# Attention stage of a two-layer hybrid trunk: equal key pieces for both row halves, and grouped-query outputs normalised four heads at a time

## The chip, the core and the metric

The kernel runs on one core of one Trainium2 chip. The metric is the device time of one execution in microseconds. Its engines each run their own instruction queue and meet only through semaphores: PE (TensorE) multiplies matrices and transposes, DVE (VectorE) reduces and does elementwise work, ACT (ScalarE) computes exponentials and copies, POOL (GpSimd) does some elementwise work, and SP issues the DMA transfers.

## The reference, cut to what matters

The program runs two layers of a trunk over 640 tokens: 512 latent tokens in four tiles of 128, and one tile of 128 context tokens. Each layer has three token mixers side by side, a merge, and a feed-forward part. The change touches only the two mixers with softmax attention:

```python
def gqa_block(q, k, v):                     # 8 query heads of 64 in groups of 4, 2 key/value heads
    s = jnp.einsum('bqkgd,bskd->bkgqs', q, k).astype(jnp.float32) * (HEAD_DIM ** -0.5)
    p = jax.nn.softmax(s, axis=-1).astype(v.dtype)
    return jnp.einsum('bkgqs,bskd->bqkgd', p, v)

def diff_block(q, k, v, lam):               # 4 heads, two score maps each, values of 128
    s = jnp.einsum('bqhmd,bshmd->bhmqs', q, k).astype(jnp.float32) * (HEAD_DIM ** -0.5)
    p = jax.nn.softmax(s, axis=-1)
    p = p[:, :, 0] - lam * p[:, :, 1]
    return jnp.einsum('bhqs,bshe->bqhe', p.astype(v.dtype), v)
```

Latent queries see 640 keys: the 512 latent ones and 128 cached ones. Context queries see only the 128 context keys. The sum over values is linear, so the division by the softmax sum may be done on the weights before it or on the output behind it.

## The kernel before, in words

`attention()` is one stage of a layer, between barriers, and is called once for each of the two layers. It is written as 36 steps (`steps`). Each of the four latent query tiles has four pairs of a step `gqa` (two query heads) and a step `diff` (one head with its two maps), and then one shorter step for the context queries (`ctx gqa` in steps 8 and 17, `ctx diff` in steps 26 and 35).

A step of a pair always has two score maps of 128 queries by 640 keys. They are computed from two halves of the 128 partitions ("low" rows 0 to 63, "high" rows 64 to 127), whose products run side by side on PE. A step goes through all engines:

- PE writes the scores (L1299 to L1306) into three PSUM banks; two such sets alternate. The low map takes bank b and the first quarter of bank b+1, the high map the last quarter of b+1 and bank b+2. Both halves use b+1, so the last product of the high rows waits until the first product of the low rows is through (`tail_scored`, L1305).
- DVE takes the negative maxima of both maps (L1462). ACT writes exp with its sums into a buffer `e` (L1402, one instruction for each map).
- DVE weighs (`weigh`). In a step `gqa` it inverts each sum and scales each map (L1476, L1479). In a step `diff` it adds the second map, scaled, to the first, in two pieces because the maps keep their keys in a different order (L1492, L1494).
- PE transposes `e` in blocks of 128 columns (L1370), 10 blocks for `gqa` and 5 for `diff`, into chunks of one PSUM bank; two banks (6 and 7) alternate, so chunk c waits until chunk c-2 has been copied out (`freed(c - 2)`). The last chunk of a step also takes the product with the values of the step before (L1329 for `gqa`, L1333 for `diff`, L1339 and L1343 for the context).
- ACT or DVE copies each chunk to `eT` and the output to `rq` (L1418, L1422 on ACT, L1545, L1518 to L1525 on DVE). A `diff` chunk that carries a `gqa` output is copied by ACT.

The order on each engine is fixed by the loops over `i` at the end of each engine's block: PE does the chunks of step i-1 with the scores of step i+2 behind the first of them; DVE does `weigh(i)`, `maximum(i + 2)`, and then its chunks of step i-1; ACT does the exponentials of step i+1 with its chunks of step i-1 between and behind them. In layer 0 PE also has modulation products here (L429, L437).

An fp32 product is two passes on PE, so each of them shows two weight loads (PEld) and two matmuls in the trace.

Of the kernel before, what the change touches and what calls it, by code (L numbers as in the profile page):

```python
# [24 lines left out]
ACT = mybir.ActivationFunctionType  # L25
# [1149 lines left out]

KEYS = [[0, 1, 2, 3, TT], [TT, 0, 1, 2, 3]]


def attention(nc, m, d, L, nxt):
# [11 lines left out]
    o_blocks = {"gqa": 1, "diff": 1, "ctx gqa": 2, "ctx diff": 2}  # L1191
    parts_of = {"gqa": 2, "diff": 1, "ctx gqa": 1, "ctx diff": 1}
    pairs = 4 if more else 0
# [5 lines left out]

    def add_chunk(first, n, o, mod, by, turn=None):  # L1200
        c = len(chunks)
        chunks.append((first, n, o, mod, by, sum(x[4] == by for x in chunks) + 1, turn))
        of_step[-1].append(c)
# [37 lines left out]
    def bank(c):  # L1241
        return m.ps[:, 6 + c % 2, :]
# [4 lines left out]
    def both(s):  # L1247

        flat_set = score_set(s)
        return bass.AP(flat_set.tensor, flat_set.offset, [list(flat_set.ap[0]), [896, 2], [1, T]])  # L1250

# [9 lines left out]
    with m.block() as block:  # L1261
# [25 lines left out]
        def _(pe):  # L1287
            def scores(s):
# [5 lines left out]
                if qt < CTX:  # L1294
                    if kind == "gqa":
                        qb, pos, kb = j, POS[qt], ((8, 10), (10, 8))[j // 2]
                    else:
                        qb, pos, kb = 4 + j, qt, (j, j)
                    nc.tensor.matmul(m.ps[:, b + 1, 0:P], m.rq[low, qb, pos, :], m.kv[low, kb[0], TT, :],  # L1299
                                     start=True, stop=True).then_inc(m.sem("tail_scored"), 1)  # L1300
                    nc.tensor.matmul(m.ps[:, b + 2, :], m.rq[high, qb, pos, :],
                                     m.kv[high, kb[1], 0:4, :].rearrange("p t c -> p (t c)"), start=True, stop=True)
                    nc.tensor.matmul(m.ps[:, b, :], m.rq[low, qb, pos, :],
                                     m.kv[low, kb[0], 0:4, :].rearrange("p t c -> p (t c)"), start=True, stop=True)
                    pe.wait_ge(m.sem("tail_scored"), sum(x[1] < CTX for x in steps[:s + 1]))  # L1305
                    last = nc.tensor.matmul(m.ps[:, b + 1, 384:512], m.rq[high, qb, pos, :], m.kv[high, kb[1], TT, :],  # L1306
                                            start=True, stop=True)
                else:
# [10 lines left out]
            def values(s, out):  # L1319
# [5 lines left out]
                if kind == "gqa":  # L1325
                    v = slice(j // 2 * HD, (j // 2 + 1) * HD)
                    for n in range(5):
                        for half in range(2):
                            last = nc.tensor.matmul(out[half * HD:(half + 1) * HD, 0:P], m.kv[:, 9, KEYS[half][n], v],  # L1329
                                                    eT[:, 5 * half + n, :], start=(n == 0), stop=(n == 4))  # L1330
                elif kind == "diff":
                    for n in range(5):
                        last = nc.tensor.matmul(out[:, 0:P], eT[:, n, :], m.kv[:, 4 + j, KEYS[0][n], :],  # L1333
                                                start=(n == 0), stop=(n == 4))
# [22 lines left out]
            for i in range(S + 2):  # L1357
# [3 lines left out]
                for c in of_step[s] if i else ():  # L1361
                    first, n, o, mod, _, _, turn = chunks[c]
                    if c >= 2:
                        pe.wait_ge(*freed(c - 2))
                    if n:
                        parts = parts_of[kind_of[s]]
                        pe.wait_ge(m.sem("e_ready"), e_count[s] + min(parts, (first + n + 4) // 5))
                        for j in range(n):
# [26 lines left out]
        def _(act):  # L1395
# [14 lines left out]
            def copy(s, c):  # L1410
                first, n, o, mod, by, _, _ = chunks[c]
                if mod is not None:
# [3 lines left out]
                elif by == "act":  # L1416
                    act.wait_ge(m.sem("chunk_done"), done_of(c))
                    ins = nc.scalar.activation(m.eT[:, s % 2, first:first + n, :].rearrange("p t c -> p (t c)"),  # L1418
                                               bank(c)[:, 0:n * P], ACT.Copy)
                    if o is not None:  # L1420
                        _, qt, j = steps[o]
                        ins = nc.scalar.activation(m.rq[:, j, POS[qt], :], bank(c)[:, n * P:(n + 1) * P], ACT.Copy)  # L1422
                    ins.then_inc(m.sem("chunk_copied_act"), 1)

# [31 lines left out]
        def _(dve):  # L1456
# [11 lines left out]
            def weigh(s):  # L1468

                kind = kind_of[s]  # L1470
                a = m.a_st[:, s, :]
                e = m.e[:, s % 3, :]
                if kind == "gqa":
                    for half in range(2):
                        dve.wait_ge(m.sem("exp_done"), 2 * s + half + 1)
                        done = order.step(nc.vector.reciprocal(a[:, 4 + half:5 + half], a[:, 2 + half:3 + half]))  # L1476
                        dve.wait_ge(*done)
                        eh = e[:, half * T:(half + 1) * T]
                        nc.vector.tensor_scalar(eh, eh, a[:, 4 + half:5 + half], None, ALU.mult  # L1479
                                                ).then_inc(m.sem("e_ready"), 1)  # L1480
                    return done
                dve.wait_ge(m.sem("exp_done"), 2 * s + 2)
                if kind == "diff":
# [6 lines left out]

                    tail_, main = slice(T, T + P), slice(T + P, 2 * T)
# [37 lines left out]
            for i in range(S + 2):  # L1529
# [5 lines left out]
                for c in of_step[s] if i else ():  # L1535
                    first, n, o, mod, by, _, turn = chunks[c]
# [1885 lines left out]
```

## Time and profile before

| what | value |
|---|---|
| median of 3 runs (lowest, highest) | 2390.71 us (2385.99, 2391.0) |
| profiled execution, its own time | 2387.86 us |
| its span in the profile | 2386.1 us |
| attention of layer 0, first score to first matmul of the next stage | 322.6 to 461.2 us |
| attention of layer 1, the same | 1497.6 to 1631.2 us |
| PE, PEld, DVE, ACT busy over the whole span | 97%, 90%, 63%, 45% |

The page gives busy time by engine for the whole program. What a change in one stage is worth is read in that stage, so the rows below come from the two stretches above. PE shows matmuls and PEld the weight loads that overlap them. A timeline row begins with its start and its length in us; what stands in square brackets is the idle time of that engine just before, and the instruction that ended it.

### The profile page before, as it was taken

What the parts mean: (1) busy time and instruction counts of PE and PEld (TensorE: products, weight loads), DVE (VectorE), ACT (ScalarE), POOL (GpSimd) and SP (SyncE); (2) the same over time, 40 slices, a digit from 0 to 9 for tenths busy, and PEclk for the clock granted to TensorE, in tenths of its full rate; (3) what the DMA queues carried; (4) which work ended last, traced back from release to release, by engine and by line L of the source; (5) the groups of instructions that cost most, each with busy time, mean ns of one, the idle gap of its engine ahead of it and who ended that gap; (6) DMA issues with size and microseconds to landing.
All of it is one profiled execution on the core that took longest, in us unless ns stands there. A gap on an engine that the chain in (4) does not pass through costs nothing. (4 is left out here: it accounts for less than half of the span.)

```text
span 2386.1 us, 40526 instructions
## 1 busy us (share of the span) xinstructions
PE 2310.7 (97%) x16311; PEld 2139.7 (90%) x16311; DVE 1495.4 (63%) x2403; ACT 1065.7 (45%) x2121; POOL 194.7 (8%) x160
## 2 busy tenths in 40 slices
PE   7999999899999999999999999999999999999999
PEld 5877877799999999999997777778999999999998
DVE  5335568677664865747643565787676658467473
ACT  5433357644442642524346333674444345344252
POOL 1330000100003000000215200010000110000000
PEclk9999999999999999999999999999999999999999
DMA  9225440122225223232231163102222432323222
GB/s 299 96 68 172 143 152 28 45 80 80 75 94 159 63 79 88 81 98 68 93 125 53 51 199 120 33 1 71 80 80 80 159 81 73 105 62 98 65 73 84
DMA packets 246666, 224.01 MB, mean 94 GB/s; under 512 B 6945, under 2 KB 232305, under 8 KB 245969
## 3 DMA queue, kind: packets, MB, share of 16 engines
q1 hardware_dynamic: 242528, 219.25, 29.7%
q8 instruction: 131, 2.15, 0.4%
q0 software_dynamic: 480, 0.66, 0.3%
q10 hardware_dynamic: 3472, 1.52, 0.2%
q14 instruction: 55, 0.44, 0.1%
HBM read 211.70 MB, written 9.70 MB: 93 GB/s over the span
## 5 line engine op out<-in xcount | busy, mean ns | idle before, releaser
L2352 ACT ACTIVATE ring_high<-raw 128x512 fp32r<-128x512 f32 (+1 forms) x278 | 158.1, 609 | 250.0 <-PE ps L2706 150.4
L2492 DVE TENSOR_TENSOR ring_low<-raw,ring_high 128x512 fp32r<-128x512 f32 (+1 forms) x278 | 204.5, 761 | 69.3 <-ACT ring_high L2352 65.1
L2771 PE MATMUL ps<-hH,ring_low 128*128 128x320 f32 x640 | 197.9, 309 | 0.3
L2771 PE MATMUL ps<-hH,ring_high 128*128 128x320 f32 x640 | 197.8, 309 | 0.0
L2771 PE MATMUL ps<-hL,ring_high 128*128 128x320 f32 x640 | 197.8, 309 | 0.0
L1564 DVE SCALAR_TENSOR_TENSOR xT<-ps,mod,xT 128x512 f32<-128x512 f32 (+1 forms) x128 | 64.0, 545 | 193.4 <-PE ps L2706 193.4
L359 PE MATMUL ps<-wH,hL 128*128 128x512 f32 (+1 forms) x460 | 176.5, 384 | 5.2 <-DVE wL L871 2.6
L359 PE MATMUL ps<-wH,hH 128*128 128x512 f32 (+1 forms) x460 | 171.0, 372 | 0.0
L2706 PE MATMUL ps<-gH,ring_low 128*128 128x320 f32 x704 | 160.9, 310 | 0.3 <-DVE xT L1564 0.3
L2706 PE MATMUL ps<-gL,ring_high 128*128 128x320 f32 x704 | 160.4, 309 | 0.0
L2706 PE MATMUL ps<-gH,ring_high 128*128 128x320 f32 x704 | 160.3, 309 | 0.0
L2771 PE MATMUL ps<-t_high,ring_low 128*128 128x320 f32 x480 | 148.5, 309 | 1.8 <-ACT f_p L2396 1.8
L2771 PE MATMUL ps<-t_high,ring_high 128*128 128x320 f32 x480 | 148.3, 309 | 0.0
L2771 PE MATMUL ps<-t_low,ring_high 128*128 128x320 f32 x480 | 148.3, 309 | 0.0
L359 PE MATMUL ps<-wL,hH 128*128 128x512 f32 (+1 forms) x400 | 147.5, 369 | 0.0
L1462 DVE TENSOR_REDUCE a_st<-ps 128x2 f32<-128x1280 f32 x64 | 95.1, 1489 | 44.3 <-PE ps L1306 43.4
L2771 PEld LDWEIGHTS ps<-hH,ring_low 128*128 128x128 f32 x640 | 120.1, 188 | 0.7 <-issue 0.7
L2771 PEld LDWEIGHTS ps<-hL,ring_high 128*128 128x128 f32 x640 | 120.1, 188 | 0.0
L2771 PEld LDWEIGHTS ps<-hH,ring_high 128*128 128x128 f32 x640 | 120.1, 188 | 0.0
L2706 PEld LDWEIGHTS ps<-gH,ring_low 128*128 128x128 f32 x704 | 117.5, 188 | 0.5 <-DVE xT L1564 0.5
L2706 PEld LDWEIGHTS ps<-gH,ring_high 128*128 128x128 f32 x704 | 117.8, 188 | 0.0
L2706 PEld LDWEIGHTS ps<-gL,ring_high 128*128 128x128 f32 x704 | 117.7, 188 | 0.0
(384 smaller groups left out, 6194.8 us busy)
## 6 DMA issues: line engine op xcount, KB each, us to landing
raw<-in_w_in SPq DMA_DIRECT2D x56, 1024.0 KB, 5.4
raw<-in_w_ffn_in SPq DMA_DIRECT2D x88, 512.0 KB, 5.2
gmod<-in_w_mod SPq DMA_DIRECT2D x24, 1024.0 KB, 8.6
raw<-in_w_ffn_out SPq DMA_DIRECT2D x16, 1024.0 KB, 5.1
b_raw<-in_w_branch SPq DMA_DIRECT2D x22, 512.0 KB, 4.4
head_w<-in_w_mod SPq DMA_DIRECT2D x8, 1024.0 KB, 12.4
modw<-in_w_mod SPq DMA_DIRECT2D x8, 1024.0 KB, 7.6
raw<-in_w_out SPq DMA_DIRECT2D x8, 1024.0 KB, 5.8
```

The source lines that it names most:

```text
L359: last = nc.tensor.matmul(m.ps[:, bank, 0:cols], tok(a[:, k0 + k, :], tt), w[:, k, :], start=(k0 + k == 0 and q == 0), stop=(k0 + k == KT ...
L1462: ins = nc.vector.tensor_reduce(m.a_st[:, s, 0:2], both(s), AX.X, ALU.max, negate=True)
L1564: ins = nc.vector.scalar_tensor_tensor(out=seg, in0=src[c], scalar=g, in1=seg, op0=ALU.mult, op1=ALU.add)
L2352: nc.scalar.activation(ring_block(m.ring_high, b, src.shape[1], src.shape[2]), src, ACT.Copy).then_inc(m.sem("w_high"), 1)
L2492: nc.vector.tensor_tensor(ring_block(m.ring_low, b, nk, cols), src, ring_block(m.ring_high, b, nk, cols).bitcast(F32), ALU.subtract).then_ ...
L2706: last = nc.tensor.matmul(m.ps[:, bank + h, 0:HALF], w[:, kk, :], a[:, k, h * HALF:(h + 1) * HALF], start=(k == 0 and q == 0), stop=(k == ...
L2771: last = nc.tensor.matmul(m.ps[:, plan.banks[n, 0][BANK[what]], 0:HALF], w[:, k, :], a[:, k, :], start=(first and k == 0 and q == 0), stop ...
```

## The change

Three things change in `attention()`, and their copies and waits follow.

1. Scores. Each half's 640 keys are taken in three pieces of 256, 128 and 256 keys (last, cached, first) instead of 512 and 128, and both halves keep them in the same order. Six products replace four. The shared bank b+1 now holds the last 256 keys of the low map and the first 256 of the high map, and the last product of the high rows waits for the product of the low rows with the last keys (`middle_scored`).
2. Weights of `gqa`. DVE no longer scales them; it only inverts both sums in one instruction. PE transposes `e` as soon as `exp` is through. At the end of each query tile a new chunk (`inv`) multiplies the inverted sums of its four heads, each spread over 64 columns, with the identity, so that they stand along the free axis in PSUM; DVE then multiplies the four outputs in `rq` by them in one instruction.
3. `diff`. The maps have one order of keys, so one instruction of 640 columns replaces the two of 512 and 128. The `diff` chunk with a `gqa` output is copied by DVE, no longer by ACT.

```diff
-KEYS = [[0, 1, 2, 3, TT], [TT, 0, 1, 2, 3]]
+KEYS = [0, 1, TT, 2, 3]
...
-        add_chunk(first, n - first, o, None, "act" if kind == "diff" and s and kind_of[s - 1] == "gqa" else "dve")
+        add_chunk(first, n - first, o, None, "dve")
+        if kind in ("ctx gqa", "ctx diff"):
+            add_chunk(0, 0, None, None, "dve", inv=s // 9)
...
-                    nc.tensor.matmul(m.ps[:, b + 1, 0:P], m.rq[low, qb, pos, :], m.kv[low, kb[0], TT, :],
-                                     start=True, stop=True).then_inc(m.sem("tail_scored"), 1)
...
-                    pe.wait_ge(m.sem("tail_scored"), sum(x[1] < CTX for x in steps[:s + 1]))
...
+                    last_keys, cached, first_keys = slice(2, 4), slice(TT, TT + 1), slice(0, 2)
...
+                    keys(low, kb[0], last_keys, b + 1, 0).then_inc(m.sem("middle_scored"), 1)
+                    keys(high, kb[1], last_keys, b + 2, P)
+                    keys(low, kb[0], cached, b, 3 * P)
+                    keys(high, kb[1], cached, b + 2, 0)
+                    keys(low, kb[0], first_keys, b, P)
+                    pe.wait_ge(m.sem("middle_scored"), sum(x[1] < CTX for x in steps[:s + 1]))
+                    last = keys(high, kb[1], first_keys, b + 1, 2 * P)
...
-                        pe.wait_ge(m.sem("e_ready"), e_count[s] + min(parts, (first + n + 4) // 5))
+                        if kind_of[s] == "gqa":
+                            pe.wait_ge(m.sem("exp_done"), 2 * s + (first + n + 4) // 5)
+                        else:
+                            pe.wait_ge(m.sem("e_ready"), e_count[s] + 1)
...
+                    if inv is not None:
+                        pe.wait_ge(m.sem("sums_inverted"), 4 * inv + 4)
+                        for j in range(4):
+                            for half in range(2):
+                                last = nc.tensor.matmul(bank(c)[half * HD:(half + 1) * HD, j * P:(j + 1) * P],
+                                                        m.a_st[:, 9 * inv + 2 * j, 4 + half:5 + half].broadcast_to([P, HD]),
+                                                        m.cst[:, K_ID:K_ID + P], start=True, stop=True)
...
-                        nc.vector.tensor_scalar(eh, eh, a[:, 4 + half:5 + half], None, ALU.mult
-                                                ).then_inc(m.sem("e_ready"), 1)
...
+                    nc.vector.reciprocal(a[:, 4:6], a[:, 2:4]).then_inc(m.sem("sums_inverted"), 1)
...
-                    nc.vector.scalar_tensor_tensor(out=e[:, 0:512], in0=e[:, main], scalar=a[:, 6:7], in1=e[:, 0:512],
-                                                   op0=ALU.mult, op1=ALU.add)
-                    nc.vector.scalar_tensor_tensor(out=e[:, 512:T], in0=e[:, tail_], scalar=a[:, 6:7], in1=e[:, 512:T],
+                    nc.vector.scalar_tensor_tensor(out=e[:, 0:T], in0=e[:, T:2 * T], scalar=a[:, 6:7], in1=e[:, 0:T],
...
+                        if inv is not None:
+                            dve.wait_ge(*freed(o_chunk[9 * inv + 6]))
+                            o4 = m.rq[:, 0:4, POS[inv], :]
+                            ins = nc.vector.tensor_tensor(o4, o4, bank(c).rearrange("p (j c) -> p j c", j=4), ALU.mult)
```

On PE, the scores of one step in the first query tile of layer 0, before, with the chunk behind them (`set1_8` is `tail_scored`, `set1_10` is `exp_done`, `set1_11` is `e_ready`, `set1_13` the copies by ACT):

```order
L1299 MATMUL ps<-kv,rq 128x128 [waits set1_10]
L1301 MATMUL ps<-kv,rq 128x512
L1303 MATMUL ps<-kv,rq 128x512
L1306 MATMUL ps<-kv,rq 128x128 [waits set1_8]
L1370 MATMUL ps<-cst,e 128x128 [waits set1_11,set1_13]
L1370 MATMUL ps<-cst,e 128x128 x3
L1370 MATMUL ps<-cst,e 128x128 [waits set1_11,set1_13]
```

The same place in the change (`set1_8` is now `middle_scored`, `set1_13` is `e_ready`, `set1_12` and `set1_14` are the copies by ACT and DVE):

```order
L1305 MATMUL ps<-kv,rq 128x256 [waits set1_10]
L1305 MATMUL ps<-kv,rq 128x256
L1305 MATMUL ps<-kv,rq 128x128 x2
L1305 MATMUL ps<-kv,rq 128x256
L1305 MATMUL ps<-kv,rq 128x256 [waits set1_8]
L1380 MATMUL ps<-cst,e 128x128 [waits set1_10,set1_14]
L1380 MATMUL ps<-cst,e 128x128 x3
L1380 MATMUL ps<-cst,e 128x128 [waits set1_10,set1_12]
L1380 MATMUL ps<-cst,e 128x128
```

Four products have become six, the waiting one has grown from 128 to 256 columns, and the transposes of a `gqa` step wait for `exp_done` instead of `e_ready`.

On PE, the end of the first query tile of layer 0, before (scores of step 11, values of step 7, first chunk of step 9):

```order
L1299 MATMUL ps<-kv,rq 128x128 [waits set1_10]
L1301 MATMUL ps<-kv,rq 128x512
L1303 MATMUL ps<-kv,rq 128x512
L1306 MATMUL ps<-kv,rq 128x128 [waits set1_8]
L1333 MATMUL ps<-kv,eT 128x128 [waits set1_13]
L1333 MATMUL ps<-kv,eT 128x128 x4
L1370 MATMUL ps<-cst,e 128x128 [waits set1_11,set1_13]
L1370 MATMUL ps<-cst,e 128x128 x3
```

In the change the eight new products (L1388) stand between the values and the next step's transposes (`set1_15` is `sums_inverted`):

```order
L1305 MATMUL ps<-kv,rq 128x128 x2
L1305 MATMUL ps<-kv,rq 128x256
L1305 MATMUL ps<-kv,rq 128x256 [waits set1_8]
L1341 MATMUL ps<-kv,eT 128x128 [waits set1_14,set1_12]
L1341 MATMUL ps<-kv,eT 128x128 x4
L1388 MATMUL ps<-cst,a_st 64x128 [waits set1_15,set1_12]
L1388 MATMUL ps<-cst,a_st 64x128 x7
L1380 MATMUL ps<-cst,e 128x128 [waits set1_10,set1_14]
L1380 MATMUL ps<-cst,e 128x128 x3
```

The first transposes of the next step (L1380) are queued behind them and wait for `set1_14`, DVE's copy of the chunk before.

On DVE, one pair of steps of layer 0, before (`set1_9` is `scores`, `set1_10` is `exp_done`, `set1_12` is `chunk_done`, `set1_19` orders DVE's own work):

```order
L1545 COPY eT<-ps 128x256 [waits set1_12]
L1520 TENSOR_SCALAR rq<-ps,a_st 128x128
L1476 RECIPROCAL a_st<-a_st 128x1 [waits set1_10]
L1479 TENSOR_SCALAR e<-e,a_st 128x640 [waits set1_19]
L1476 RECIPROCAL a_st<-a_st 128x1 [waits set1_10]
L1479 TENSOR_SCALAR e<-e,a_st 128x640 [waits set1_19]
L1462 TENSOR_REDUCE a_st<-ps 128x2 [waits set1_9]
L1484 RECIPROCAL a_st<-a_st 128x2 [waits set1_10]
L1486 SCALAR_TENSOR_TENSOR a_st<-a_st,nlam 128x1 [waits set1_19]
L1492 SCALAR_TENSOR_TENSOR e<-e,a_st 128x512 [waits set1_19]
L1494 SCALAR_TENSOR_TENSOR e<-e,a_st 128x128
```

The same pair in the change (`chunk_done` is now `set1_11`, DVE's own order `set1_20`):

```order
L1553 COPY eT<-ps 128x256 [waits set1_11]
L1524 TENSOR_SCALAR rq<-ps,a_st 128x128
L1488 RECIPROCAL a_st<-a_st 128x2 [waits set1_10]
L1475 TENSOR_REDUCE a_st<-ps 128x2 [waits set1_9]
L1553 COPY eT<-ps 128x128 [waits set1_11]
L1522 COPY rq<-ps 128x128
L1491 RECIPROCAL a_st<-a_st 128x2 [waits set1_10]
L1493 SCALAR_TENSOR_TENSOR a_st<-a_st,nlam 128x1 [waits set1_20]
L1498 SCALAR_TENSOR_TENSOR e<-e,a_st 128x640 [waits set1_20]
```

The two scalings (L1479) are gone, the two additions are one (L1498), and two copies that ACT had (L1553 of 128 columns, L1522) are queued between the maximum and the `diff` step's inverse.

## Rows read from the trace of the kernel before

**Rows 1.** Windows, busy time: both attention stages, and a quarter of layer 1's.

```profile
core 0: us, PE busy (x) PEld busy (x) DVE busy (x) ACT busy (x) POOL busy (x), PEclk, DMA share, GB/s
322.56:461.23 138.67, 130.01 (x1180) 99.61 (x1180) 111.62 (x225) 100.06 (x288) 13.58 (x20) 1.00 0.19 60
1497.61:1631.20 133.59, 123.13 (x1044) 95.98 (x1044) 109.96 (x217) 98.32 (x284) 12.24 (x20) 0.99 0.05 16
1528.36:1558.40 30.04, 30.04 (x266) 23.79 (x265) 26.61 (x53) 23.74 (x71) 2.68 (x4) 1.00 0.01 1
```

**Rows 2.** Timeline of PE and its weight loads, one pair of steps, layer 1.

```profile
1543.03 0.37 PE L1299 MATMUL ps<-kv,rq 64*128 64x128 f32 x1
...
1543.25 0.27 PE L1299 MATMUL ps<-kv,rq 64*128 64x128 f32 x1
...
1543.57 0.59 PE L1301 MATMUL ps<-kv,rq 64*128 64x512 f32 x1
1543.57 0.19 PEld L1306 LDWEIGHTS ps<-kv,rq 64*128 64x128 f32 x1
...
1544.00 0.38 PE L1306 MATMUL ps<-kv,rq 64*128 64x128 f32 x2
...
1544.31 0.87 PE L1370 MATMUL ps<-cst,e 128*128 128x128 f32 x6
...
1545.02 1.28 PE L1333 MATMUL ps<-kv,eT 128*128 128x128 f32 x10
...
1547.95 0.33 PE L1370 MATMUL ps<-cst,e 128*128 128x128 f32 x1
...
1548.21 1.31 PE L1329 MATMUL ps<-eT,kv 128*64 128x128 f32 x20
...
1549.45 0.66 PE L1370 MATMUL ps<-cst,e 128*128 128x128 f32 x4
```

**Rows 3.** Timeline of DVE in the same pair.

```profile
1544.43 1.49 DVE L1462 TENSOR_REDUCE a_st<-ps 128x2 f32<-128x1280 f32 x1 [0.38 <-PE ps L1306]
1546.34 0.42 DVE L1545 COPY eT<-ps 128x256 f32<-128x256 f32 x1 [0.42 <-PE ps L1333]
```

**Rows 4.** Groups by line, each shape apart, in 1528.36:1558.40: DVE's pieces.

```profile
L1479 DVE TENSOR_SCALAR e<-e,a_st 128x640 f32<-128x640 f32 x8 | 4.4, 553 | 0.3
...
L1492 DVE SCALAR_TENSOR_TENSOR e<-e,a_st 128x512 f32<-128x512 f32 x4 | 3.0, 752 | 0.1
...
L1494 DVE SCALAR_TENSOR_TENSOR e<-e,a_st 128x128 f32<-128x128 f32 x4 | 1.8, 446 | 0.0
...
L1502 DVE TENSOR_TENSOR e<-e,a_q 128x512 f32<-128x512 f32 x1 | 0.7, 691 | 0.0
```

**Rows 5.** Timeline of the weight loads: third score step of layer 1.

```profile
1502.27 0.28 PEld L1299 LDWEIGHTS ps<-kv,rq 64*128 64x128 f32 x1 [2.39 <-ACT e L1402]
```

**Rows 6.** Timeline behind the third context step (step 26), layer 0.

```profile
427.06 0.66 PE L1370 MATMUL ps<-cst,e 128*128 128x128 f32 x4
427.18 1.49 DVE L1462 TENSOR_REDUCE a_st<-ps 128x2 f32<-128x1280 f32 x1 [1.96 <-PE ps L1306]
...
429.32 0.66 PE L1370 MATMUL ps<-cst,e 128*128 128x128 f32 x4 [0.32 <-DVE rq L1520]
...
431.40 0.66 PE L1370 MATMUL ps<-cst,e 128*128 128x128 f32 x4 [0.38 <-ACT eT L1418]
```

**Rows 7.** Timeline at the end of layer 0's stage.

```profile
454.93 1.35 PE L1333 MATMUL ps<-kv,eT 128*128 128x128 f32 x10 [0.27 <-ACT rq L1422]
...
456.93 2.28 DVE L328 TENSOR_TENSOR wL<-raw,wH 128x2048 fp32r<-128x2048 f32 x1
...
459.12 0.42 DVE L1525 TENSOR_TENSOR rq<-ps,a_q 128x256 f32<-128x256 f32 x1
```

**Rows 8.** Waits of PE in layer 1's stage: total us, times, longest.

```profile
PE ps L1370 <- ACT eT L1418: 3.3, 6, 0.9
PE ps L1299 <- ACT e L1402: 2.2, 1, 2.2
```

More of the change, by code:

```diff
@@ L1191, in attention @@
     o_blocks = {"gqa": 1, "diff": 1, "ctx gqa": 2, "ctx diff": 2}
-    parts_of = {"gqa": 2, "diff": 1, "ctx gqa": 1, "ctx diff": 1}
+    parts_of = {"gqa": 0, "diff": 1, "ctx gqa": 1, "ctx diff": 1}
     pairs = 4 if more else 0
@@ L1198, in attention, with add_chunk @@
     chunks, of_step = [], []
-    def add_chunk(first, n, o, mod, by, turn=None):
+    def add_chunk(first, n, o, mod, by, turn=None, inv=None):
         c = len(chunks)
-        chunks.append((first, n, o, mod, by, sum(x[4] == by for x in chunks) + 1, turn))
+        chunks.append((first, n, o, mod, by, sum(x[4] == by for x in chunks) + 1, turn, inv))
         of_step[-1].append(c)
@@ L1249, in both @@
         flat_set = score_set(s)
-        return bass.AP(flat_set.tensor, flat_set.offset, [list(flat_set.ap[0]), [896, 2], [1, T]])
+        return bass.AP(flat_set.tensor, flat_set.offset + P, [list(flat_set.ap[0]), [T, 2], [1, T]])
     def quad(s):
@@ L1298, in scores, with keys @@
                         qb, pos, kb = 4 + j, qt, (j, j)
-                    nc.tensor.matmul(m.ps[:, b + 1, 0:P], m.rq[low, qb, pos, :], m.kv[low, kb[0], TT, :],
-                                     start=True, stop=True).then_inc(m.sem("tail_scored"), 1)
[L1301 to L1304, printed above, removed]
-                    pe.wait_ge(m.sem("tail_scored"), sum(x[1] < CTX for x in steps[:s + 1]))
-                    last = nc.tensor.matmul(m.ps[:, b + 1, 384:512], m.rq[high, qb, pos, :], m.kv[high, kb[1], TT, :],
-                                            start=True, stop=True)
+                    last_keys, cached, first_keys = slice(2, 4), slice(TT, TT + 1), slice(0, 2)
+                    def keys(rows, block, tiles, bank_, at):
+                        n = (tiles.stop - tiles.start) * P
+                        return nc.tensor.matmul(m.ps[:, bank_, at:at + n], m.rq[rows, qb, pos, :],
+                                                m.kv[rows, block, tiles, :].rearrange("p t c -> p (t c)"),
+                                                start=True, stop=True)
+                    keys(low, kb[0], last_keys, b + 1, 0).then_inc(m.sem("middle_scored"), 1)
[5 more added lines that the diff above has]
+                    last = keys(high, kb[1], first_keys, b + 1, 2 * P)
                 else:
@@ L1328, in values @@
                         for half in range(2):
-                            last = nc.tensor.matmul(out[half * HD:(half + 1) * HD, 0:P], m.kv[:, 9, KEYS[half][n], v],
+                            last = nc.tensor.matmul(out[half * HD:(half + 1) * HD, 0:P], m.kv[:, 9, KEYS[n], v],
                                                     eT[:, 5 * half + n, :], start=(n == 0), stop=(n == 4))
@@ L1332, in values @@
                     for n in range(5):
-                        last = nc.tensor.matmul(out[:, 0:P], eT[:, n, :], m.kv[:, 4 + j, KEYS[0][n], :],
+                        last = nc.tensor.matmul(out[:, 0:P], eT[:, n, :], m.kv[:, 4 + j, KEYS[n], :],
                                                 start=(n == 0), stop=(n == 4))
@@ L1361, in _ @@
                 for c in of_step[s] if i else ():
-                    first, n, o, mod, _, _, turn = chunks[c]
+                    first, n, o, mod, _, _, turn, inv = chunks[c]
                     if c >= 2:
@@ L1365, in _ @@
                     if n:
-                        parts = parts_of[kind_of[s]]
-                        pe.wait_ge(m.sem("e_ready"), e_count[s] + min(parts, (first + n + 4) // 5))
+                        if kind_of[s] == "gqa":
+                            pe.wait_ge(m.sem("exp_done"), 2 * s + (first + n + 4) // 5)
+                        else:
+                            pe.wait_ge(m.sem("e_ready"), e_count[s] + 1)
                         for j in range(n):
@@ L1410, in copy @@
             def copy(s, c):
-                first, n, o, mod, by, _, _ = chunks[c]
+                first, n, o, mod, by = chunks[c][:5]
                 if mod is not None:
@@ L1417, in copy @@
                     act.wait_ge(m.sem("chunk_done"), done_of(c))
[L1418 to L1423, printed above, removed]
+                    nc.scalar.activation(m.eT[:, s % 2, first:first + n, :].rearrange("p t c -> p (t c)"),
+                                         bank(c)[:, 0:n * P], ACT.Copy).then_inc(m.sem("chunk_copied_act"), 1)
             def square(s):
@@ L1472, in weigh @@
                 e = m.e[:, s % 3, :]
+                dve.wait_ge(m.sem("exp_done"), 2 * s + 2)
                 if kind == "gqa":
[L1474 to L1478, printed above, removed]
-                        nc.vector.tensor_scalar(eh, eh, a[:, 4 + half:5 + half], None, ALU.mult
-                                                ).then_inc(m.sem("e_ready"), 1)
-                    return done
-                dve.wait_ge(m.sem("exp_done"), 2 * s + 2)
+                    nc.vector.reciprocal(a[:, 4:6], a[:, 2:4]).then_inc(m.sem("sums_inverted"), 1)
+                    return
                 if kind == "diff":
@@ L1535, in _ @@
                 for c in of_step[s] if i else ():
-                    first, n, o, mod, by, _, turn = chunks[c]
+                    first, n, o, mod, by, _, turn, inv = chunks[c]
                     if by == "dve":
                         dve.wait_ge(m.sem("chunk_done"), done_of(c))
+                        if inv is not None:
+                            dve.wait_ge(*freed(o_chunk[9 * inv + 6]))
+                            o4 = m.rq[:, 0:4, POS[inv], :]
+                            ins = nc.vector.tensor_tensor(o4, o4, bank(c).rearrange("p (j c) -> p j c", j=4), ALU.mult)
                         if turn is not None:
```

1 line of the change is left out of this document (removed).

## The prediction

> **What bounds the kernel now.** I read the windows of the two attention stages first, because nothing else is touched. They last 138.67 and 133.59 us, together 11% of the span, and all that the change can give or cost lies there [rows 1]. Then I cut one quarter out of layer 1's stage, four pairs of steps and one context step. There PE has work in flight for 30.04 of 30.04 us, DVE for 26.61, ACT for 23.74 [rows 1]. A busy PE need not be a PE at its limit, so the timeline of one pair comes next. On PE each item starts where the one before lets it: the scores begin at 1543.03, the six transposes at 1544.31, the ten passes of the values at 1545.02, and so on without a gap that another engine ends [rows 2]. DVE, in contrast, stands idle twice in the pair, 0.38 us until PE's last score product and 0.42 us until PE's values [rows 3]. So PE sets the pace inside the stage, and DVE and ACT follow. PE waits for others only at the edges: in layer 1 it waits 2.2 us for the first exponentials, and 3.3 us in six places for a copy by ACT [rows 8].
>
> That decides how the change is to be priced: what PE issues more counts in full, what DVE and ACT issue less counts only where PE waits for them.
>
> **What DVE and ACT lose and gain.** For each pair DVE drops two scalings of 0.553 us and, for 0.752 + 0.446 us, gets one addition; 640 columns at the slope of those two rows are some 0.85 us, so it saves 0.35 there [rows 4]. It takes over two copies of 128 columns from PSUM; 256 cost 0.42 [rows 3], so they are put at 0.3 each. That is 1.11 + 0.35 - 0.6 = 0.86 us less for a pair, 27 us of DVE time in 32 pairs. I cost all of it at zero inside the pairs: PE's work, which is no shorter, covers it. The two copies also sit well. They are queued behind a maximum of 1.49 us that starts when the scores end, and PE's single transpose and values (1547.95 to 1549.45, 1.50 us) take as long [rows 2, 3], so DVE is free when the values are. Behind the copies waits the `diff` step's addition, then the next maximum; 0.6 us of copies are paid out of the two scalings that stood before. The bounds for this item are zero and, if every wait of PE for ACT's copies went in both stages, about -4 us. I take -1.2, a third of layer 1's 3.3 us [rows 8], because the late copies there stem from engines that now have slack.
>
> **Scores, 64 steps.** The columns are the same. Before, each half streams 128 + 512 columns in two passes. The first pass starts at 1543.03 and the second at 1543.25, so 0.11 us pass before the first weights are in, since two passes of 128 columns are otherwise 0.11 us apart (two last 0.38, one 0.27) [rows 2]. A pass of 512 takes 0.43 (1543.57 to 1544.00), one of 256 half that. The waiting product's weights are loaded at 1543.57, the very time when the pass before it starts on these rows and makes room, so its wait costs nothing today: what it waits for, the second pass of L1299, ends at 1543.52.
>
> In the change the product that is waited for has 256 columns. Its second pass starts 0.11 + 0.21 = 0.32 after the step's start and lasts 0.38 (between 0.27 for 128 and 0.59 for 512 columns), so it ends at 0.70, and a semaphore is seen 0.05 later (the last score product ends at 1544.38, DVE starts at 1544.43 [rows 2, 3]). The weights of the last product could go in when the second pass of the cached keys starts, at 0.11 + 0.43 + 0.11 = 0.65. They go in at 0.75 or 0.76, so the high rows finish 0.11 us late, and the transposes behind, which use all rows, with them. 64 x 0.11 = 7.0 us. The bounds are zero, if the wait holds only the matmul and not its weights, and twice that, 14 us, if the late load shows whole (0.19 [rows 2]). I take 0.11 because the nearest row has a weight load held by such a wait: at 1502.27 the load starts only when the exponential has released its PSUM bank, though its operands had been there from the start [rows 5].
>
> [...]
>
> **The inverted sums, eight chunks.** Each has 8 products of two passes, in two column halves side by side like L1329: 8 x 0.107 = 0.86 us. L1329's twenty passes show what surrounds them: from 1548.21 to the next transposes at 1549.45 are 1.24 us, 0.17 more than ten times 0.107; and the one transpose ahead takes 0.26 until 1548.21, 0.15 more than its 0.107 [rows 2]. So a chunk between values and transposes costs 0.86 + 0.15 + 0.17 = 1.18 us. In steps 8 and 17 nothing hides it: 4 x 1.18 = 4.7 us (3.4 if the gaps went, 6.1 if PE also waited 0.35 for DVE's multiplication, 0.69 long by [rows 4]).
>
> Behind step 26 it does more. Today PE does the next step's first transposes at 427.06, then scores, then waits at 429.32 for DVE's copy of the `ctx diff` chunk, which is queued behind the maximum of 427.18 [rows 6]. Two banks alternate, and the new chunk takes one of them, so now the first transposes wait for that copy. They and the scores, 429.32 - 427.06 - 0.32 = 1.94 us of work that used to go ahead of it, come behind it. A wait of 0.38 at 431.40 goes [rows 6]. 2 x 1.56 = 3.1 us (1 to 4).
>
> At the end of the stage PE is idle anyway and the chunk is covered, but DVE's multiplication is not. In layer 0 the values at 454.93 end at 456.28; the chunk's passes and their end take until 457.29, the multiplication until 458.0, and the conversion of 2.28 us (L328) that started at 456.93 comes behind it, with the last output behind that [rows 7]: 1.1 us. In layer 1 the conversion ran earlier; 0.2 for the last product. Together 1.3 us (0.5 to 2).
>
> **The sum.** 7.0 + 4.7 + 3.1 + 1.3 - 1.2 = 14.9 us. On the profiled execution's 2387.86 that makes 2402.8, on the median of the runs, 2.9 us higher, 2405.6. I say 2404.
>
> **Rivals.**
> The wait is not late. Then the 7.0 us go and 7.9 stay: 2396 to 2399. For it speaks that today's load comes only 0.05 us after what it waits for; against it [rows 5]. If PE's waits shrink by the full 4 us as well, 5 are left, and the bound of no change is near.
>
> DVE is the bound, and the kernel gets faster. DVE is busy 89% of the quarter. If its queue made the 30.04 us, 32 pairs would be 0.86 us shorter each, and the eight multiplications would give back 5.5: -22 us, 2366 to 2369. It decides if a pair's PE work stretches to fill the time, so that a shorter DVE chain lets scores start earlier. Against it stand both idle pieces of DVE, ended by PE [rows 3].
>
> [...]
>
> The new wait costs double. With 14 us for the scores and the upper ends of the chunks the sum is 24 us or more: 2412 to 2416.
>
> **How the numbers follow.** Forecast 0.60 (own range 2397 to 2411), wait not late 0.22, DVE the bound 0.07, double 0.11. A measurement of this kernel can tell about 0.2%, 4.8 us, from no change. The forecast and the double case are slower; of the second case I put half under 0.2%, since the runs before spread over 5 us: slower 0.82, same 0.11, faster 0.07. The range leaves out the fast case and the worst ends: 2392 to 2414.
>
> **What would show it.** The quarter of layer 1 should be about 0.9 us longer from the scores (eight steps) and 1.18 from its chunk, with PE still filled; the load for the last product some 0.1 us later in the step; DVE's share down from 89% to under 80%, its idle time still ended by PE; the first transposes after step 26 waiting for DVE by about 1 us; the conversion at the end of layer 0's stage 1.1 us later. I am wrong if PE shows waits for DVE or ACT in the pairs that went, if the quarter is shorter than 30.04 us, or if the last product's load is as early as before.

## The result and the profile after

The changed kernel takes 2395.98 us in the median of nine runs (2392.3 to 2398.99), the kernel before 2390.17 beside it: 1.0029 times as long (95% interval 1.0021 to 1.0038). Run again later, eight runs gave 2397.27 against 2389.85, again 1.0029 (1.0019 to 1.0039). The change makes the kernel slower by 5.8 us in the one comparison and 7.4 in the other. I had said 2404, with an own range of the likeliest case from 2397: the direction holds, and the size was too large.

The first view after is the one that the prediction began with, the windows of both attention stages and of the same quarter of layer 1 [rows 1], here with the busy time of PE, PEld, DVE, ACT and POOL, then the granted clock.

```profile
323.40:469.06 145.66, 137.16 (x1372) 106.78 (x1373) 100.48 (x197) 95.61 (x256) 9.19 (x20) 1.00 0.18 58
1503.89:1640.88 136.99, 129.79 (x1236) 103.06 (x1237) 99.44 (x189) 94.07 (x252) 9.95 (x20) 0.99 0.05 15
1534.59:1566.61 32.02, 32.02 (x315) 25.58 (x313) 24.02 (x46) 22.82 (x62) 1.83 (x4) 1.00 0.01 1
```

The stages are 7.0 and 3.4 us longer, 10.4 together. The quarter is 32.02 instead of 30.04 us: 1.98 more, where 0.9 for eight score steps and 1.18 for a chunk had been added up. PE still has work in flight for all of it, and DVE's share fell from 89% to 75%.

PE's timeline of one pair, beside [rows 2]:

```profile
1550.84 1.45 PE L1305 MATMUL ps<-kv,rq 64*128 64x256 f32 x12
1552.22 0.87 PE L1380 MATMUL ps<-cst,e 128*128 128x128 f32 x6
1552.93 1.28 PE L1341 MATMUL ps<-kv,eT 128*128 128x128 f32 x10
1554.04 0.60 PE L1380 MATMUL ps<-cst,e 128*128 128x128 f32 x4
```

From the scores to the transposes are 1.38 us; before they were 1.28 (1543.03 to 1544.31). Everything else in the pair is as long as it was. The weight loads at the end of the same score step, in three rows that begin later each time (a row counts all loads from its start to the end of the step):

```profile
1551.48 0.40 PEld L1305 LDWEIGHTS ps<-kv,rq 64*128 64x128 f32 x4
...
1551.59 0.29 PEld L1305 LDWEIGHTS ps<-kv,rq 64*128 64x128 f32 x3
...
1551.70 0.19 PEld L1305 LDWEIGHTS ps<-kv,rq 64*128 64x128 f32 x1
```

Both halves load twice for their last product. The low rows load at 1551.48 and 1551.59, 0.11 apart. The high rows, which wait, load at 1551.59 and 1551.70: 0.75 and 0.86 us after the step's start, 0.11 later than the low rows. PE's last two passes of this step, in two rows:

```profile
1551.81 0.47 PE L1305 MATMUL ps<-kv,rq 64*128 64x256 f32 x2
...
1551.91 0.38 PE L1305 MATMUL ps<-kv,rq 64*128 64x256 f32 x1
```

The low rows have the same three products and no wait; their last pass starts at 1551.81, that of the high rows at 1551.91. These 0.10 us are what the step is longer.

DVE in this pair, beside [rows 3]; the brackets are its idle time and what ended it:

```profile
1552.32 1.49 DVE L1475 TENSOR_REDUCE a_st<-ps 128x2 f32<-128x1280 f32 x1 [0.22 <-PE ps L1305]
...
1554.24 0.42 DVE L1553 COPY eT<-ps 128x256 f32<-128x256 f32 x1 [0.43 <-PE ps L1341]
...
1556.06 1.49 DVE L1475 TENSOR_REDUCE a_st<-ps 128x2 f32<-128x1280 f32 x1 [1.06 <-PE ps L1305]
```

All three waits are for PE, and where the scalings stood it now waits 1.06 us. Its pieces in the quarter, grouped by line with each shape apart (busy us, mean ns), beside [rows 4]:

```profile
L1498 DVE SCALAR_TENSOR_TENSOR e<-e,a_st 128x640 f32<-128x640 f32 x4 | 3.5, 885 | 0.1
...
L1553 DVE COPY eT<-ps 128x128 f32<-128x128 f32 x4 | 1.2, 292 | 0.9 <-PE ps L1337 0.8
L1522 DVE COPY rq<-ps 128x128 f32<-128x128 f32 x4 | 1.1, 280 | 0.0
...
L1546 DVE TENSOR_TENSOR rq<-rq,ps 128x512 f32<-128x512 f32 x1 | 0.7, 687 | 0.6 <-PE ps L1388 0.6
```

A chunk of inverted sums inside layer 1, on PE:

```profile
1541.08 1.38 PE L1341 MATMUL ps<-kv,eT 128*128 128x128 f32 x10
1542.39 1.09 PE L1388 MATMUL ps<-cst,a_st 128*64 128x128 f32 x16
1543.42 0.66 PE L1380 MATMUL ps<-cst,e 128*128 128x128 f32 x4
```

Its sixteen passes take 1.03 us until the next transposes begin, and nothing lies beside them on PE. Behind step 26 of layer 0, beside [rows 6], all engines:

```profile
431.49 1.45 PE L1305 MATMUL ps<-kv,rq 64*128 64x256 f32 x12
...
432.87 1.09 PE L1388 MATMUL ps<-cst,a_st 128*64 128x128 f32 x16
432.98 1.49 DVE L1475 TENSOR_REDUCE a_st<-ps 128x2 f32<-128x1280 f32 x1 [2.85 <-PE ps L1305]
434.39 0.41 DVE L1553 COPY eT<-ps 128x256 f32<-128x256 f32 x1
434.72 0.34 DVE L1524 TENSOR_SCALAR rq<-ps,a_st 128x128 f32<-128x128 f32 x1
...
435.12 0.66 PE L1380 MATMUL ps<-cst,e 128*128 128x128 f32 x4 [1.15 <-DVE rq L1524]
```

The first transposes wait 1.15 us for the copy of the chunk before, which stands behind DVE's maximum. At the end of layer 0, beside [rows 7]:

```profile
461.69 1.35 PE L1341 MATMUL ps<-kv,eT 128*128 128x128 f32 x10 [0.31 <-DVE rq L1522]
...
464.11 0.69 DVE L1546 TENSOR_TENSOR rq<-rq,ps 128x512 f32<-128x512 f32 x1 [0.35 <-PE ps L1388]
...
464.72 2.28 DVE L328 TENSOR_TENSOR wL<-raw,wH 128x2048 fp32r<-128x2048 f32 x1
466.92 0.42 DVE L1529 TENSOR_TENSOR rq<-ps,a_q 128x256 f32<-128x256 f32 x1
```

The conversion starts 3.03 us behind the start of the values; before it was 2.00. And PE's waits in layer 1, beside [rows 8] (total us, times, longest):

```profile
PE ps L1305 <- ACT e L1419: 2.2, 1, 2.2
PE ps L1380 <- DVE rq L1524: 1.5, 2, 1.2
...
PE ps L1380 <- ACT eT L1435: 0.7, 2, 0.5
```

The waits for ACT's copies fell from 3.3 to 0.7 us.

### The profile page after: what moved, and what is told of

Read it like the earlier page. It is cut to its first block and busy times, and to the rows that moved or that the text cites. A ratio compares the mean times of both kernels' runs of the same rounds, so it can differ in the third digit from the quotient of the medians.

```text
span 2394.2 us, 41190 instructions
## 1 busy us (share of the span) xinstructions
PE 2324.0 (97%) x16695; PEld 2153.0 (90%) x16695; DVE 1472.7 (62%) x2347; ACT 1057.0 (44%) x2057; POOL 187.7 (8%) x160
## 5 line engine op out<-in xcount | busy, mean ns | idle before, releaser
L1419 ACT ACTIVATE e<-ps,a_st 128x640 f32<-128x640 f32 x128 | 101.5, 794 | 53.9 <-DVE a_st L1475 38.0
```

Of the source, the lines that this page charges most:

```text
L1419: ins = nc.scalar.activation(m.e[:, s % 3, half * T:(half + 1) * T], both(s)[:, half, :], ACT.Exp, bias=m.a_st[:, s, half:half + 1], accum ...
```

## Experiments

The table gathers all runs. The stages are both windows (first score to first matmul of the next stage) of one profile; before is 272.26 us. The last column is the mean granted clock over a kernel's runs.

| kernel | stages, us | against before | the same at full clock | median, us | ratio (95%) | clock |
|---|---|---|---|---|---|---|
| changed | 282.65 | +10.4 | +11.1 | 2395.98 | 1.0029 (1.0021 to 1.0038) | 0.9929 |
| changed, again | 282.65 | +10.4 | +11.1 | 2397.27 | 1.0029 (1.0019 to 1.0039) | 0.9924 |
| scores only | 276.30 | +4.0 | +5.2 | 2394.19 | 1.0019 (1.0010 to 1.0028) | 0.9922 |
| old scores | 276.67 | +4.4 | +5.6 | 2391.98 | 1.0011 (1.0002 to 1.0020) | 0.9925 |
| no inverse | 273.75 | +1.5 | +2.6 | 2391.93 | 1.0011 (1.0002 to 1.0020) | 0.9914 |
| early wait | 277.27 | +5.0 | +6.2 | 2396.29 | 1.0030 (1.0019 to 1.0041) | 0.9919 |
| later wait | 295.90 | +23.6 | +24.0 | 2412.19 | 1.0097 (1.0083 to 1.0111) | 0.9920 |
| relief only | 268.92 | -3.3 | -2.7 | 2387.70 | 0.9991 (0.9982 to 0.9999) | 0.9915 |
| moved | 275.68 | +3.4 | +4.6 | 2390.28 | 0.9998 (0.9989 to 1.0007) | 0.9935 |
| before, early wait | 272.14 | -0.1 | +0.6 | 2386.97 | 0.9992 (0.9984 to 1.0001) | 0.9920 |
| spread padding | 280.12 | +7.9 | +6.3 | 2397.18 | 1.0032 (1.0020 to 1.0045) | 0.9916 |
| lump padding | 278.90 | +6.6 | +7.0 | 2397.51 | 1.0035 (1.0024 to 1.0046) | 0.9914 |

The column at full clock takes out what half clock (a granted clock of 0.50, the lowest in windows of 2 us of any of these profiles; the changed kernel shows it from 1510 to 1512 us) costs in the stages. It is read from the first scores to those of step 4, here in layer 0 and layer 1 of before and in layer 1 of the changed kernel:

```profile
322.59:333.42 10.83, 9.12 (x78) 6.01 (x79) 8.83 (x15) 7.87 (x17) 0.00 (x0) 1.00 0.95 307
1497.64:1509.62 11.98, 8.86 (x47) 6.07 (x47) 8.83 (x15) 7.59 (x16) 0.00 (x0) 0.86 0.52 161
1503.89:1515.35 11.46, 8.80 (x63) 6.49 (x63) 7.54 (x10) 7.49 (x16) 0.00 (x0) 0.85 0.55 167
```

Both layers take the same time for this to 0.01 us where neither has half clock there (10.83 and 10.83 in old scores). So half clock costs 11.98 - 10.83 = 1.15 us in the stages of before and 11.46 - 10.99 = 0.47 in those of the changed kernel. The same reading gives 0.47 for *relief only*, 0.45 for *before, early wait*, 0.79 for *later wait* and *lump padding*, and 1.14 for *spread padding*, which loses 1.59 more in layer 0, between the scores of steps 4 and 5. In layer 1 the clock falls within 2 us of the end of PE's wait of 2.2 us for the first exponentials (in before the wait ends at 1502.27 us, and from 1502 to 1504 us the granted clock is 0.56); the kernels without half clock there have the same wait.

**The parts apart.** Three kernels split the change. *Scores only* is before with the new score pieces, the one key order and the single addition:

```diff
-KEYS = [[0, 1, 2, 3, TT], [TT, 0, 1, 2, 3]]
+KEYS = [0, 1, TT, 2, 3]
...
+                    keys(low, kb[0], last_keys, b + 1, 0).then_inc(m.sem("middle_scored"), 1)
...
+                    last = keys(high, kb[1], first_keys, b + 1, 2 * P)
```

> The kernel before with the new score pieces, one order of keys and the single addition of 640 columns; grouped-query weights are still scaled by DVE and the copies stay on ACT. Theory (PE sets the pace, and the last score product's weights are loaded late because of the longer product it waits for): every one of the 64 score steps takes 1.38 us from its first product to the transposes instead of 1.28, both attention stages are about 3.2 us longer, the program +5 to +7 us. Rival (the scores' cost is hidden, and the change is slower only through the inverse chunks): score steps longer in the trace but the program within 2 us of before.

*Old scores* is the changed kernel with these lines taken back.

> The change with the old scores (512 and 128 columns, two orders of keys, two additions), but with unscaled weights, the inverse chunks and the copies on DVE. Theory: score steps 1.28 us; inverse chunks cost 1.18 us in steps 8 and 17 and about 1.6 behind step 26, the end of layer 0 1.1 us; waits of PE for copies in the stages go by 4 to 5 us; the program 0 to +4 us against before, and about 6.4 us under the change. Rival (inverse chunks carry the whole loss): +6 us or more against before.

*No inverse* is the changed kernel without its chunks of inverted sums:

```diff
-        if kind in ("ctx gqa", "ctx diff"):
-            add_chunk(0, 0, None, None, "dve", inv=s // 9)
```

> The change without the inverse chunks: the latent grouped-query outputs are left undivided by their softmax sums (eight chunks of PE and eight multiplications of DVE are left out). Theory: scores +6.4 us, less the 4 to 5 us of PE waits that the relief of DVE and ACT takes away; the waits for DVE behind step 26 fall from 1.15 us to about 0.3; the program 0 to +3 us against before, and 5 to 8 us under the change. Rival (the relief is worth no more than the 1.2 us of the forecast): +5 us or more against before.

Measured: +4.7, +2.5 and +2.4 us in time, and +5.2, +5.6 and +2.6 in the stages at full clock. The chunks are the larger part: taking them out shortens the stages of the changed kernel by 8.4 us, taking out the score pieces by 5.5. Scores only came just under its +5 to +7. Old scores and no inverse lie in their ranges against before, but in time each is only 4 us under the changed kernel's first median and 5.3 under its second, where I had said about 6.4 and 5 to 8.

**The wait among the scores.** *Early wait* cuts the pieces so that the product that is waited for has 128 columns, as before, with five products, one order of keys and nothing else changed:

```diff
-                    keys(low, kb[0], last_keys, b + 1, 0).then_inc(m.sem("middle_scored"), 1)
-                    keys(high, kb[1], last_keys, b + 2, P)
...
+                    keys(low, kb[0], cached, b + 1, 0).then_inc(m.sem("tail_scored"), 1)
+                    keys(high, kb[1], slice(1, 4), b + 2, 0)
+                    keys(low, kb[0], first_four, b, 0)
+                    keys(high, kb[1], cached, b + 2, 3 * P)
...
+                    last = keys(high, kb[1], slice(0, 1), b + 1, 3 * P)
```

> The change with another cut of the scores that keeps one order of keys: low rows 128 (cached, shared bank) and 512; high rows 384, 128 and last 128 in the shared bank, so that the product waited for is short again and far ahead. Theory: the load for the last product is back in its natural place, score steps take 1.28 us again with five products, the program is 6 to 7 us under the change, that is 0 to +2 us against before. Rival (more products, or the single order of keys as such, make the step longer): score steps stay at 1.35 us or more and the program within 2 us of the change.

*Later wait* keeps all six products and waits for the low rows' second one:

```diff
-                    keys(low, kb[0], last_keys, b + 1, 0).then_inc(m.sem("middle_scored"), 1)
+                    keys(low, kb[0], last_keys, b + 1, 0)
...
-                    keys(low, kb[0], cached, b, 3 * P)
+                    keys(low, kb[0], cached, b, 3 * P).then_inc(m.sem("middle_scored"), 1)
```

> The changed kernel with one wait moved: the last score product of the high rows waits for the low rows' second product (128 cached keys) instead of their first one. Products and columns are the same six. My theory: the lateness of the wait makes the score step long, so 64 steps grow from 1.38 us (scores to transposes) to about 1.49, the two stages from 282.7 to about 289 us, and the time from 2396 to 2400-2404. Rival: six products instead of four make the step long, whatever the wait: step 1.38 us, stages 282.7, time 2395-2397.

PE's timeline of one score step, early wait:

```profile
1544.31 1.36 PE L1305 MATMUL ps<-kv,rq 64*128 64x128 f32 x10
1545.60 0.66 PE L1379 MATMUL ps<-cst,e 128*128 128x128 f32 x4
```

and later wait:

```profile
1563.65 1.67 PE L1305 MATMUL ps<-kv,rq 64*128 64x256 f32 x12
1565.25 0.87 PE L1380 MATMUL ps<-cst,e 128*128 128x128 f32 x6
```

The step lasts 1.29 us with the early wait, 1.38 in the changed kernel and 1.60 with the later one, at the same columns. The same six products take 1.38 or 1.60 by the place of the wait alone. That by itself leaves room for a price of six products; the low rows of the changed kernel, 0.10 us ahead of the high rows with three products of their own, close it, and the rival (six products are long in themselves) is out. The later wait cost twice what I expected: 13.2 us in the stages, 0.21 a step, and 16 in time. Its held weight load shows the size:

```profile
1564.62 0.18 PEld L1305 LDWEIGHTS ps<-kv,rq 64*128 64x128 f32 x1
```

It goes in 0.97 us after the step's start instead of 0.75, and the step is longer by the same 0.22. The early wait's time is a miss: its stages are some 5 us shorter than the changed kernel's, its median is the same. Both intervals reach over 2 us to each side, and the clock (0.9919 against 0.9929 and 0.9924) takes 1.2 to 2.4 us of it back. In the profiled executions, 2396.30 and 2395.98 us, the 5.4 us that its stages are shorter are lost outside them, where the code is the same (2117.2 us against 2111.5). I hold the length of the steps for shown and the gain in time for not shown.

*Before, early wait* puts this cut and the single addition into the kernel before, on the lines of the diff above.

> The kernel before with equal key order for both row halves and the single addition, cut so that the product that is waited for has 128 columns as before (low rows 128 + 512, high rows 384 + 128 + 128). Theory: the lateness of the wait is the price of equal key order, not the order itself: steps of 1.29 us (scores to transposes), stages 271.5 to 273 us, time 2389-2391. Rival: one product more for the high rows costs as much: 1.38 us, stages 276, time 2393-2395.

Steps of 1.29 us and stages of 272.14, as the theory said: one key order by itself costs 0.01 us a step, 0.6 us in the stages at full clock. The time came 2 us under my range; it is 0.08% under before with an interval that reaches 1.0001, so it is no faster version that can be told from before.

**What DVE and ACT give back.** *Relief only* takes out of the changed kernel both what PE does more in the scores (and with it the single addition) and the chunks:

```diff
-        if kind in ("ctx gqa", "ctx diff"):
-            add_chunk(0, 0, None, None, "dve", inv=s // 9)
...
-KEYS = [0, 1, TT, 2, 3]
+KEYS = [[0, 1, 2, 3, TT], [TT, 0, 1, 2, 3]]
```

> The changed kernel with the score pieces of before and without the eight chunks of inverted sums (the grouped-query latent outputs stay undivided, so that part of the computation is left out). What is left is what DVE and ACT lose and gain. Theory from the traces of the changed kernel: about 3 us of PE's waits go, most of them in layer 1, so the stages last about 269 us against 272.3 and the time is 2386-2388. Rival, the term as forecast (-1.2): stages 271, time 2388-2390. Second rival, DVE is the bound: pairs shorter than 7.01 us, time under 2372.

Its windows, and PE's waits for ACT's copies in layer 0 and layer 1:

```profile
324.09:462.18 138.09, 129.96 (x1180) 99.71 (x1181) 99.77 (x209) 95.22 (x256) 10.70 (x20) 1.00 0.19 61
1498.31:1629.14 130.83, 122.82 (x1045) 96.05 (x1045) 98.63 (x201) 93.49 (x252) 9.80 (x20) 0.99 0.05 16
```

```profile
PE ps L1372 <- ACT eT L1427: 2.1, 5, 0.8
PE ps L1372 <- ACT eT L1427: 1.4, 5, 0.5
```

In layer 0 of before the row was

```profile
PE ps L1370 <- ACT eT L1418: 2.7, 5, 0.8
```

The stages are 3.3 us shorter, 2.7 at full clock, and the time 2.4 us; stages and time came as the theory said. That is what 23 us less work on DVE (221.6 to 198.4 in the two stages) and 10 less on ACT are worth. They go where PE waited for copies: between the scores of step 5 and of step 28 no step of either layer is shorter than before. In layer 1, 1.6 us go between the scores of step 32 and of step 35, and in both layers 0.5 behind those. The pair stays at 7.01 us (3.37 and 3.64 between score starts), so the rival that DVE is the bound is out. Scores only and no inverse differ by nearly the same relief, and neither has half clock at the start of layer 1's stage: 2.6 us.

**The chunks in another place.** *Moved* has the old scores, and each chunk stands in the next quarter's first step:

```diff
-        if kind in ("ctx gqa", "ctx diff"):
-            add_chunk(0, 0, None, None, "dve", inv=s // 9)
...
+        if s % 9 == 0 and s:
+            add_chunk(0, 0, None, None, "dve", inv=s // 9 - 1)
```

> The changed kernel with the score pieces of before and the chunks of inverted sums moved: each stands in front of the last chunk of the first step of the next quarter, the last one behind the last output, so none stands behind step 26. Theory: the score term (6.4 us) and the term of step 26 (2.2 us) go, the chunks still cost 1.17 us each and DVE's and ACT's relief (-3.3 us) stays: stages 272 to 275 us against 272.3 before, time 2389-2392, no difference from before that can be told. Rival: the chunk only moves the late copy, and the first transposes of another step wait for it: stages 277 or more, as with the chunks in their old place, time 2392 or more.

The stages came to 275.68, just over my range: I had let step 26's term go and forgotten that its chunk of 1.2 us then stands in a pair, six chunks in place of four. The time cannot be told from before. At full clock they are 4.6 us above before: six chunks of 1.17 less 2.7 of relief are 4.3. At these prices I expect no place for the chunks to make a faster kernel, but only these two were tried.

**Does time in the stages come out of the program?** Two kernels repeat transposes in the kernel before; the first is

```diff
-                        for j in range(n):
+                        for j in [*range(n)] + [n - 1] * (o is not None):
```

> The kernel before with one transpose repeated in each step (same input, same output, 128 columns, 0.107 us): 64 to 72 of them, +6.9 to +7.7 us of PE work in the two stages, nothing else changed. It asks whether time added in the stages comes out in full in the time of the whole program. If it does: 2396-2398, the mean granted clock as before (0.9918). If added time moves the stretches of half clock elsewhere in the program: 2392-2395 at a mean clock of about 0.993, as the changed kernel showed.

and the second repeats one of them 32 times in step 12 of each stage.

> The kernel before with 32 repeated transposes in one place of each stage (thirteenth step): +3.4 us of PE work in each, +6.9 together. If added time comes out in full: 2395-2397 at a mean clock of 0.9918. If it moves the stretches of half clock: off from that by 2 to 4 us, and not as the spread padding does, with the mean clock off by 0.001.

> The changed kernel once more, unchanged. Its stages last 10.4 us longer than those of before, its time came out 5.8 us longer, and its mean granted clock in nine runs was 0.9929 against 0.9918. If the clock of those nine runs was the luck of few runs: 2398-2400 now at a mean clock near 0.992, stages again 282.7. If it belongs to the kernel: 2395-2397 at 0.993.

The paddings lengthened the stages by 6.3 and 7.0 us at full clock and the time by 7.0 and 7.4: in full, the second just above its range. The changed kernel, run again, has the same stages to 0.01 us, and its time grew by 7.4 at a clock of 0.9924, 5.8 before at 0.9929. Neither answer that I had written fits: the clock lies between. Over its 17 runs 0.9927 against 0.9918 of before is 2.1 us of 2390 less lost to half clock. One place can be seen in the profiles: the first 7 us behind layer 1's stage ran at 0.76 of full clock before,

```profile
1631.23:1638.23 7.00, 7.00 (x37) 7.00 (x38) 4.24 (x6) 5.15 (x8) 0.00 (x0) 0.76 0.00 0
```

and at full clock after:

```profile
1640.88:1647.88 7.00, 7.00 (x48) 7.00 (x49) 4.23 (x6) 5.15 (x8) 0.00 (x0) 1.00 0.00 1
```

In the same 7 us PE issues 48 matmuls instead of 37. This code is the same in both kernels, and PE came out of the same idle time of 2.19 us. It is no mark of the change: this place is at full clock in the profiles of scores only, old scores, later wait and moved too, and at 0.59 to 0.77 in the other six.

## Why the prediction was right in direction and 7 to 8 us too high

- **PE sets the pace: right.** The quarter grew by 1.98 us against 2.08 worked out. DVE lost a tenth of its work in the stages and only PE's waits shrank.
- **Scores, +7.0: right in mechanism and nearly in size.** The loads of the waiting product go in at 0.75 us, the very time of the prediction, and the step is 0.10 longer: 64 x 0.10 = 6.4. In the stages 5.2 to 5.5 of it come out, since steps in which PE waits for a copy by ACT anyway do not grow (in layer 1 of scores only, those behind the scores of step 30). The low rows' load goes in at 1551.48, while passes of the step run. The high rows' load, behind a semaphore, goes in at 1551.59, 0.11 us later; that a wait holds the load too, [rows 5] had shown for another wait, of 2.39 us. The total by itself would have misled: 2396 to 2399 was the price of the rival "the wait is not late", and early wait and later wait show that rival wrong.
- **Chunks in steps 8 and 17, +4.7: right.** In layer 0 the scores of step 11 and step 12, between which step 8's chunk stands, start 3.03 us apart before and 4.30 after; less 0.10 for the score step that is 1.17, where 1.18 was said. In layer 1 it is 1.17 for both; step 17's in layer 0, beside modulation products, took 1.27.
- **Behind step 26, +3.1: right place, too dear.** From the scores of step 27 to those of step 32 it is 17.99 us before and 19.65 after in layer 0, 18.15 and 19.71 in layer 1. Less 5 x 0.10 that is 1.16 and 1.06, 2.2 together. I had put 1.94 us of work behind the copy and taken one wait of 0.38 back; PE waits 1.15 there, and its chunk lies under DVE's maximum until then.
- **Stage ends, +1.3: layer 0's delay of 1.03 us came as said.** It shows again in the first matmul of the next stage, 7.37 us behind the start of the values instead of 6.33. Layer 1's end grew by 0.12 where 0.2 was said (5.09 to 5.21 us).
- **Relief, -1.2: the term that failed.** By itself it is -2.7 at full clock. The working took a third of layer 1's waits for copies, a share that no row gave, and had -4 as its far end. The waits for ACT's copies came to 6.0 us in both stages of before (3.3 [rows 8] and 2.7); 3.5 are left in relief only. So neither the third nor the whole was right, and no row of before gave the share.
- **The sum.** At full clock the kernels with and without each part put the scores at 5.2 to 5.5, the eight chunks with all that follows them at 8.2 to 8.4, and the relief at -2.6 to -2.7. With 5.3, 8.3 and -2.6 that is 11.0; the changed kernel shows 11.1. The prediction had 7.0, 9.1 (4.7 + 3.1 + 1.3) and -1.2, so 14.9 was 4 us too high in the stages.
- **From the stages to the time: a step that the prediction did not have.** 10.4 us in the stages came out as 5.8 and 7.4 in the medians. The two profiled executions of the changed kernel (2395.98 and 2398.01 us) are 8.1 and 10.2 us longer than that of before (2387.86): outside the stages they are 2.3 and 0.2 us shorter, and half clock there takes 1.7 us less in the first and as much as before in the second. So in a profile the time of the stages comes out to within 0.6 us, less what half clock gives back elsewhere. In the medians the granted clock of the runs accounts for 2.1 of the 3 to 4.6 us. The rest stays open: the paddings show one to one within 1 us, so it is no general loss. Whether the change itself keeps the clock up is not shown either. The kernels with chunks ran at 0.9919 to 0.9935, those without at 0.9914 to 0.9922, and these ranges touch.

## What to carry to other kernels

Price work on the engine that sets the pace in full, and work taken off the others by no more than the waits that name them: here 2.7 us, where these waits were 6.0. In this kernel a semaphore between two products on PE held the second one's weights too: a step lasted 1.29 us when it waited for a first product of 128 columns, 1.38 for a first one of 256, and 1.60 for the second one. A division moved from weights to outputs was no gain here, where the kernel spreads it with products on PE: the eight chunks cost 8.3 us, and the work that left DVE and ACT gave back 2.7.

## What was not expected of the hardware

Half clock (granted 0.50) falls in short stretches whose place changes from one execution to the next: of the two profiles of the changed kernel one has a granted clock of 0.50 from 212 to 214 us, the other 1.00. In windows of 2 us, the time lost to it before the last microseconds adds up to 17.1 us in the profile of before, and to 15.4 and 17.1 in two profiles of the changed kernel, whose stages agree to 0.01 us. A gain of 3 us in a stage of this kernel is therefore better read from the stage than from the time, and there too only beside the granted clock: 0.7 of the 11.1 us stood hidden in it.
